# Token groups turned on chip, one convolution operation per tap, preparations and inversions regrouped

**Trace summary.** How to read it: one execution, slowest core, us unless ns; L and a number is a source line. 1 busy time by engine, 2 the same in 40 slices (tenths; PEclk the granted TensorE clock), 3 DMA queues, 4 the chain that set the end, 5 groups by cost and what they waited for, 6 DMA issues and landing times.

```text
span 1234.9 us, 16584 instructions; the slowest of 8 cores (1200.8 to 1234.9 us)
## 1 busy us (share of the span) xinstructions
PE 972.5 (79%) x6274; PEld 898.7 (73%) x6274; DVE 750.1 (61%) x1864; ACT 405.9 (33%) x734; POOL 210.3 (17%) x134
## 2 busy tenths in 40 slices
PE   1927798999977684575578788977777999949998
PEld 0315796889867674475578788877767999949998
DVE  3375899999859977693497577865542232063320
ACT  1355135657534333224233343431132111022110
POOL 0051101012024323512121323332200000000000
PEclk9966898888878896787788899998888999979999
DMA  9804325443258587868632887775559772946834
GB/s 292 273 1 134 122 72 157 130 141 113 62 144 191 146 244 202 255 196 221 143 102 84 240 269 237 229 251 178 193 159 368 261 271 75 352 187 232 293 107 154
DMA packets 143990, 231.05 MB, mean 187 GB/s; under 512 B 51567, under 2 KB 99815, under 8 KB 141863
## 3 DMA queue, kind: packets, MB, share of 16 engines
q1 hardware_dynamic: 141607, 221.60, 57.7%
q10 hardware_dynamic: 2304, 8.39, 2.2%
HBM read 204.57 MB, written 25.39 MB: 186 GB/s over the span
## 4 chain that ended last, share of the span: by engine, by line
PE 44%; DVE 22%; DMA 12%; issue 8%; SPq 7%; ACT 4%; POOL 2%; DVEq 0%; ACTq 0%; POOLq 0%
PE ps L473 8%; PE ps L1088 7%; PE ps L1092 7%; PE ps L1101 7%; DVE acc L547 5%; DMA astc<-ada_t_in 4%; DMA adac<-ada_c_in 3%; DVE acc L545 2%; SPq L775 2%; PE ps L480 2%; PE ps L1515 2%; DVE astg L370 1%; SPq L671 1%; PE ps L875 1%; PE ps L904 1%
## 5 line engine op out<-in xcount | busy, mean ns | idle before, releaser
L473 PE MATMUL ps<-pxh,wh 128*128 128x446 f32 (+1 forms) x408 | 172.3, 422 | 30.3 <-DVE pxl L1382 30.3
L547 DVE SCALAR_TENSOR_TENSOR acc<-pad,small,acc 128x132 f32<-128x132 f32 (+2 forms) x576 | 193.6, 408 | 2.0
L473 PE MATMUL ps<-pxl,wh 128*128 128x446 f32 (+1 forms) x408 | 159.0, 390 | 0.0
L473 PE MATMUL ps<-pxh,wl 128*128 128x446 f32 (+1 forms) x408 | 158.9, 389 | 0.0
L473 PEld LDWEIGHTS ps<-pxh,wh 128*128 128x128 f32 x408 | 85.6, 210 | 45.1 <-issue 26.6
L1088 PE MATMUL ps<-wide,wgu 128*128 128x148 f32 (+1 forms) x704 | 94.8, 290 | 12.7 <-DVE wide L1072 12.7
L1088 PEld LDWEIGHTS ps<-wide,wgu 128*128 128x128 f32 x704 | 90.3, 197 | 13.1 <-DVE wide L1072 13.1
L718 PE MATMUL ps<-k 128*128 128x128 f32 x240 | 43.8, 357 | 71.0 <-DVE nt L708 51.9
L359 POOL TENSOR_TENSOR wl<-wraw,wh 128x1024 fp32r<-128x1024 f32 x17 | 45.2, 2658 | 312.2 <-ACT wh L355 245.0
L718 PEld LDWEIGHTS ps<-k 128*128 128x128 f32 x240 | 41.2, 265 | 74.1 <-issue 53.7
L473 PEld LDWEIGHTS ps<-pxl,wh 128*128 128x128 f32 x408 | 85.7, 210 | 10.5 <-issue 5.7
(11 more groups left out here) (229 smaller groups left out, 1756.3 us busy)
## 6 DMA issues: line engine op xcount, KB each, us to landing
wgu<-w_units_in SPq DMA_DIRECT2D x49, 1024.0 KB, 6.1
astc<-ada_t_in SPq DMA_DIRECT2D x48, 512.0 KB, 8.1
wdn<-w_down_in SPq DMA_DIRECT2D x16, 1408.0 KB, 11.2
astg<-ada_t_in SPq DMA_DIRECT2D x32, 512.0 KB, 5.8
k<-k_scratch SPq DMA_DIRECT2D x30, 512.0 KB, 6.3
wraw<-w_units_in SPq DMA_DIRECT2D x17, 512.0 KB, 8.0
wqb<-w_units_in ACTq DMA_DIRECT2D x16, 512.0 KB, 6.4
gcr<-gc_scratch SPq DMA_DIRECT2D x15, 512.0 KB, 10.6
```

Of the source, the lines that this page charges most:

```text
L473: mm = pe.matmul(out, wt[v % 2][:, k * P:(k + 1) * P], x, start=k == 0 and n == 0, stop=k == KT - 1 and n == 2)
L547: ins = dve.scalar_tensor_tensor(a[:, o:o + w], p_[:, o + j:o + j + w], wt, a[:, o:o + w], ALU.mult, ALU.add)
```

**Timings so far.**

- runs, us: 1213.64, 1220.16, 1220.89 (median 1220.16)
- profiled execution, span of its slowest core (5), us: 1234.9
- spans of the other cores, us: 1200.8 to 1220.3
- PE, DVE, ACT, POOL busy, us: 972.5, 750.1, 405.9, 210.3
- projection's last slot, chain, out-projection on core 5, us: ends 460; 577 to 918; from 918
- chain that ended last, share of the span: PE 44%, DVE 22%, DMA 12%

**Task.**

```python
p = h @ w_in
qkv = silu(dw_conv(p[..., :3 * DN_DIM], conv_w))          # 5 taps over tokens
q, k, v = l2norm(heads[0]), l2norm(heads[1]), heads[2]     # 8 heads of 128
beta = sigmoid(gates[:2]); g = -exp(a_log) * softplus(gates[2:] + dt_bias)   # one pair per direction
# per direction (backward: on flipped tokens), chunks of tokens:
gc = cumsum(g); decay = exp(gc_i - gc_j) below the diagonal
t_mat = beta * (k k^T) * decay + I                         # inverted by blocks
# then chunk by chunk: S = S * exp(g_last) + k_dec^T (u - w S);  o = q_dec S + (q k^T * decay) v_new
```

**Patch.** Tokens stay in natural order in the slots: POOL copies each x tile's slot columns and DVE copies the reversed ones back where a flag per slot says so; flags and edge masks are made from the input in some two dozen small operations at the start, one of them on PE. With that, the convolution needs one operation per tap: tap 0 on ACT, taps 1 to 4 on DVE (L571), 1332 columns each; the k norm comes one unit earlier (LAG). The gates' running sums are made by a forward and a backward product added up in PSUM, a piece later. Lates go to 53 in the slots, five per slot, and 27 in the chain. Units are renumbered so that sets are: context, slots 4 to 7, slots 8 to 10, window. The mask is made per slot unit on POOL and added in place in one of three buffers, into which the gates' row is loaded directly. Prep 0 comes after slot 11, three preps in each of slots 12 to 15 as events after pieces and between taps, two in slot 16. Inversions go set by set in single dependent steps: set 0 in slots 14 to 16, set 1 in the window stage, sets 2 and 3 in eight steps per chain unit; sets of slots are blended by direction before and after. The window's order becomes four z units, q, four z units.

```diff
-U_CF, U_WF, U_CB, U_WB, U_S = (0, 1), (2, 3), (4, 5), (6, 7), tuple(range(8, 8 + NS))
+U_CF, U_CB, U_S, U_WF, U_WB = (0, 1), (2, 3), tuple(range(4, 4 + NS)), (11, 12), (13, 14)
 NU = 8 + NS
-SETS = [(0, 1, 2, 3), (4, 5, 6, 7), (8, 9, 10, 11), (12, 13, 14)]
+SETS = [(0, 1, 2, 3), (4, 5, 6, 7), (8, 9, 10), (11, 12, 13, 14)]
...
+BACK = {2, 3, 13, 14}
+TURNED = {0: 64, 3: 64}
+EITHER = (1, 2)
+CHAIN = [0, 1, 2, 3] + list(U_S) + [11, 13, 12, 14]
...
-LATE0 = 4 * KT
+LATE0 = KT + 45
...
-            if (v, i) == (2, 1):
+            if (v, i) == (2, 2):
                 pe.wait_ge(g_dve, G_GU)
                 nh = NU * HEADS
-                for b, m in enumerate((K_TRIF, K_TRIB, K_ONES)):
-                    mm = pe.matmul(ps[:, 7 * HALF + b * nh:7 * HALF + (b + 1) * nh], cst(m), gu_[:, :], start=True, stop=True)
+                for b, ms in enumerate(((K_TRIF, K_TRIB), (K_ONES, K_ONES))):
+                    out = ps[:, 7 * HALF + b * nh:7 * HALF + (b + 1) * nh]
+                    pe.matmul(out, cst(ms[0]), gu_[:, :], start=True, stop=False)
+                    mm = pe.matmul(out, cst(ms[1]), gb_[:, :], start=False, stop=True)
...
+        LAG = 2
...
-                if i == 2 and ev(v, 0) is not None:
-                    prep_pe(pe, ev(v, 0))
+                if i and ev(v, i - 1) is not None:
+                    prep_pe(pe, ev(v, i - 1))
...
+                act.activation(a[:, :], pad[v % 2][:, 0:CV], ACT.Copy, scale=conv_tap(kv, h, 0)).then_inc(p_tap, 1)
...
+        def proj_dve(dve, v, mid):
+            if kind(v - LAG - 1) == "k":
+                dve.wait_ge(l_rs, kidx(v - LAG - 1) + 1)
+                dve.tensor_tensor(abuf(v - LAG - 1)[:, :], abuf(v - LAG - 1)[:, :], rs[:, :], ALU.mult).then_inc(l_done, 1)
+            if kind(v - 1) not in ("k", "v"):
+                mid()
+                return
+            u = v - 1
+            kv, h = (0, u - 1) if kind(u) == "k" else (1, u - 1 - HEADS)
+            a, p_ = abuf(u), pad[u % 2]
+            dve.wait_ge(p_tap, u)
+            for j in range(1, TAPS):
+                if j == 3:
+                    mid()
+                if j > 1:
+                    dve.wait_ge(cv_self, (TAPS - 2) * (u - 1) + j - 1)
+                ins = dve.scalar_tensor_tensor(a[:, :], p_[:, j:j + CV], conv_tap(kv, h, j), a[:, :], ALU.mult, ALU.add)
+                ins.then_inc(cv_self if j < TAPS - 1 else p_conv, 1)
...
+        def k_load(sp, u):
             need(sp, s_["kk_made"], 2 * (u - 1))
...
+            sp.dma_start(v8(k1[u % 2]), kd[:, :, SRC[u]:SRC[u] + P].rearrange("h p c -> p h c")).then_inc(k_loaded[u % 2], 16)
+
+        def gcr_load(sp, u):
+            need(sp, s_["nt_made"], u - NG + 1)
+            need(sp, s_["g_incl"], wins_before(max(u - NG + 1, 0)))
+            sp.dma_start(G[u % NG][:, :], gcd[u:u + 1, :].to_broadcast([P, BW])).then_inc(gcr_loaded[u % NG], 16)
...
+                m = dirm[j % 2][:, :]
+                need(pool, s_["g_masked"], u - 1)
+                pool.tensor_scalar(m, cst(K_SD), sc(C_DIRU + 2 * j + 1), None, ALU.mult).then_inc(dir_made, 1)
+                pool.wait_ge(dir_made, 2 * j + 1)
+                pool.tensor_tensor(m, m, cst(K_SF), ALU.add).then_inc(dir_made, 1)
+                pool.wait_ge(dir_made, 2 * j + 2)
+            pool.tensor_tensor(v8(G[u % NG]), v8(G[u % NG]), m.rearrange("p (x c) -> p x c", x=1).to_broadcast([P, HEADS, P]), ALU.add).then_inc(s_["g_masked"], 1)
...
+                    if s in TURNED:
+                        o = TURNED[s]
+                        chain(dve.tensor_copy(as3(x, o), turned(b, o)))
+                        chain(dve.tensor_copy(b[o:n, :], x[o:n, :]))
+                    else:
+                        chain(dve.tensor_scalar(as3(x), turned(b), back, None, ALU.mult))
+                        chain(dve.scalar_tensor_tensor(b[0:n, :], b[0:n, :], fore, x[0:n, :], ALU.mult, ALU.add))
+                    chain(dve.memset(x[0:n, :], 0.0))
+                    chain(dve.memset(x[0:n, 0:BW:BLK + 1], 1.0))
+                elif k < BLK:
+                    j = BLK - k
+                    w = BLK - j
+                    r = t[0:n, 0:j * w].rearrange("p (r c) -> p r c", c=w)
+                    chain(dve.tensor_tensor(r, as3(b)[:, 0:j, j:j + 1].to_broadcast([n, j, w]), as3(x)[:, j:j + 1, j:BLK].to_broadcast([n, j, w]), ALU.mult))
+                    chain(dve.tensor_tensor(as3(x)[:, 0:j, j:BLK], as3(x)[:, 0:j, j:BLK], r, ALU.subtract))
+                else:
+                    if s == 1:
+                        all_stored(dve, 2 * HEADS)
+                    ins = dve.tensor_copy(as3(xt), turned(x))
+                    if s in EITHER:
+                        chain(ins)
+                        chain(dve.tensor_scalar(b[0:n, :], x[0:n, :], fore, None, ALU.mult))
+                        chain(dve.scalar_tensor_tensor(b[0:n, :], xt[0:n, :], back, b[0:n, :], ALU.mult, ALU.add))
+                        chain(dve.tensor_scalar(xt[0:n, :], xt[0:n, :], fore, None, ALU.mult))
+                        ins = dve.scalar_tensor_tensor(xt[0:n, :], x[0:n, :], back, xt[0:n, :], ALU.mult, ALU.add)
+                    ins.then_inc(s_["inv_turned"], 1)
...
-        EV_SLOT = {12: (None, 0)} | {13 + i: (1 + 2 * i, 2 + 2 * i) for i in range(4)}
-        EV_WIN = {i: 9 + i for i in range(NU - 9)}
+        EV_SLOT = {11: (None, None, 0)} | {12 + i: (1 + 3 * i, 2 + 3 * i, 3 + 3 * i) for i in range(4)} | {16: (13, 14, None)}
         ev = lambda v, e: EV_SLOT[v][e] if v in EV_SLOT else None
-        NSLOT = W_CUT + 3
-        late_slot = lambda v: range(0, KT) if v == 0 else range(KT + 3 * (v - 2), KT + 3 * (v - 1)) if 2 <= v < 10 else range(0)
-        LATE_N = [0, 0, 0, 4, 4, 4, 4, 4, 4, 4, 4, 4, 4, 4, 4]
-        INV_AT = [0, 10, 20, BLK + 1]
+        NSLOT = W_CUT + 1
+        late_slot = lambda v: range(0, KT) if v == 0 else range(KT + 5 * (v - 2), KT + 5 * (v - 1)) if 2 <= v < 11 else range(0)
+        LATE_N = [0, 0, 0, 0, 0, 2, 2, 2, 2, 2, 3, 3, 3, 4, 4]
+        INV_SLOT = {14: (0, 10), 15: (10, 22), 16: (22, BLK + 1)}
+        INV_WIN = (BLK + 1, 2 * (BLK + 1))
+        INV_N = [2 * (BLK + 1) + min(8 * n, 2 * (BLK + 1)) for n in range(16)]
...
-                if u - 1 in (3, 7):
-                    blk_load(sp, (u - 1) // 4)
+                if u in (6, 10):
+                    blk_load(sp, u // 4 - 1)
...
+            inv_store(sp, 0)
             all_stored(sp, 2 * HEADS)
             sp.wait_ge(gi_stored, 16 * len(QCOL))
             sp.wait_ge(zeroed, 4)
             for n in range(2):
-                inv_store(sp, n)
-            for n in range(2):
                 chain_load(sp, n)
-            for b in range(2, 4):
-                blk_load(sp, b)
+            blk_load(sp, 2)
+            inv_store(sp, 1)
+            blk_load(sp, 3)
...
+                pool.tensor_copy(ny[k % 2][:, SLOT0:WIN0], xsv[:, k, SLOT0:WIN0]).then_inc(x_copied, 1)
...
+                there = xsv[:, k, SLOT0:WIN0].rearrange("p (j c) -> p j c", j=NS)
+                other = ny[k % 2][:, SLOT0:WIN0].rearrange("p (j c) -> p j c", j=NS)[:, :, ::-1]
+                dve.copy_predicated(there, whole(1, SLOTW).bitcast(mybir.dt.uint32), other).then_inc(x_turned, 1)
...
+            inv_run(dve, ichain, INV_WIN[0], INV_WIN[0] + 12)
+            for i in range(0, HEADS, 2):
+                win_dve(dve, i, wchain)
+                inv_run(dve, ichain, INV_WIN[0] + 12 + 5 * (i // 2), INV_WIN[0] + 17 + 5 * (i // 2))
+            inv_run(dve, ichain, INV_WIN[0] + 32, INV_WIN[1])
```

453 lines of the change are left out of this document (225 added, 228 removed).

**Forecast.** DVE, on core 5 also PE, was taken to bound the early slots, waits the middle, PE the tail. Stage ends of 335, 455, 517 and 820 plus a tail of 317 gave 1137, forecast 1140 us, range 1095 to 1190.

**Outcome.** The edit saved 3.8% of the run time.

The changed kernel takes 1175.17 us (median of four runs, 1170.55 to 1209.31), the kernel before 1220.53 beside it. The ratio is 0.962, its interval 0.957 to 0.967: 3.8% faster, 45 us, inside the range, but little more than half of the 80 that were forecast. Some executions are some per cent longer, with one die's cores at a lower granted clock (the 1209.31 is one); the ratios leave them out, and stages are read from one profiled execution of each kernel. The cores of the profiled execution lie close together; the slowest is core 1.

The account below looks back on a forecast made before the run.

Parts of the forecast that it names:

- Opening and gates: Start and unit 2: copies and turns add 2 us (0.5 to 5); PE's gates wait shrinks by 6, leaving 1.
- Slots 3 to 10: Projection k slots: DVE 16.6 plus POOL collisions, 18 to 19, taken as 18.8 us a slot; saves 3 in all.
- rival 1: Projection slots run at 17.1 us, at full clock with the fifth load under 5 us; total 1125, chance 0.16.
- Prep 0: After slot 11: stall for the last k head and products together 7 us; stall bounds 1 and 9.
- Slots 12 to 16: Slots with 14 preps and set 0's inversion: 120 us in all, bounds 105 and 140, ending at 455.
- rival 4: Preps get no denser, 13.3 us each through store, load, mask, exp, product: +66, total 1206, chance 0.08.
- Rival 5: Masks stretch beside inversion, each prep's loop growing from 13.3 to 18.2 us: +135, total 1275, chance 0.04.
- rival 2: Granted clock stays at 0.81 in slots 12 to 16: 2.1 us more per slot, total 1151, chance 0.13.
- Rival 3: POOL and DVE block each other in slots 14 and 15, 2.2 us per POOL operation: +18, total 1158, chance 0.14.
- Window stage: From PE's last slot to the chain: slot 16's DVE rest, set 1, q convolution and tail, 62 us (50 to 75).
- Chain: From 341 to 303 us: block wait -15.4, late loads -35, single-step inversion and other work +12; bounds 285 and 325.
- Tail: From the out-projection's start to the end, PE-bound: unchanged at 317 us.

Follow-up runs that it names:

- a1: Changed kernel with a slot's late-weight loads issued ahead of its v store on SP; ratio 0.970 to the kernel before.
- b1: Changed kernel with the 62 inversion steps of sets 2 and 3 left out of the chain (output wrong); chain 281.0 us, median core's end 1122.6.
- c2: Changed kernel with a1, a2 (first mask before weight split), a3 (block loads spread), b2, and v store and weight load behind the next slot's first event; 1132.69 us, 0.927.
- c3: c2 without POOL's inclusive decays of the last three units (output wrong); slot 16 at 31.6 us, median core's end 1119.4.
- a4: Changed kernel with set 0's inversion moved from slots 14 to 16 to the head of the window stage; ratio 0.978 to the kernel before.
- b4: Changed kernel with lates distributed as before, three a slot and four a chain unit; 1194.11 us, ratio 0.979.
- b2: Changed kernel with sets 2 and 3 inverted in alternating steps in units 1 to 3, both stored after unit 4's loads; 1158.6 us, ratio 0.943.

**Why the prediction was right and wrong, by its steps.**

The total came out inside the range in part by luck. Unit 12 started 20 us ahead of the forecast, since slots 3 to 10 went by a rival and not by its own reckoning, and slots 12 to 16 and the chain took 52 more than forecast; without those 20 the sum stands at 1189, at the end of the range (1190). Two of the prediction's own signs went against it: chain units after the fourth took 21 to 26 us where over 22 was to show it wrong, and the out-projection began at 853, not at 800 to 845. Late loads are also still on the chain of waits (5.9% of its stretch from 529 to 853 on core 1).

**Opening and gates: right.** The first matmul comes 1.1 us later on the median core (2 predicted, bounds 0.5 and 5). A copy on POOL takes 0.96, just under the lower bound of 1.07, and a turn on DVE 1.53; the two make 2.5 a tile, between the 2 and 5.2 given. PE's wait for the gates is 1.2, predicted 1.

**Slots 3 to 10: the size missed; rival 1 happened.** The step was DVE's slot of 16.6 with a fifth late that loads in 5.8 behind the first, "18 to 19" with collisions. A slot takes 16.81, against 17.1 in the rival. That DVE's own 16.6 lies near it is chance, since PE sets the slot. An operation of the convolution takes 1.61 in the median (1.56 predicted), and its collisions are there (mean 1.94). What failed is the fifth load. In DVE's timeline the first and the fifth late of a slot are

```profile
218.57 1.21 DVE L384 CUSTOM_DVE_ANT_0 astg<-astg,srow 128x1024 f32<-128x1024 f32 x1
...
223.38 1.23 DVE L384 CUSTOM_DVE_ANT_0 astg<-astg,srow 128x1024 f32<-128x1024 f32 x1 [0.15 <-DMA astg<-ada_t_in]
```

The fifth load lands 3.6 us after the first late gave its buffer free, where 5.8 + 0.5 were reckoned, and the three lates between hide all of it but 0.15. Then PE is the bound, and at full clock. Core 5's 0.81 is shown by no core of the kernel after in these slots. PE ends unit 11 at 302.8 where 328 was predicted: core 5 had been 6 behind the median core, slot 3 starts 7 earlier, and nine slots shorter by 2.1 make 19; 334.7 - 32 = 303.

**Prep 0: 12.6 instead of 7.** Its wait of 9.28 lies past its upper bound of 9 for the stall, the products took 3.5. a1 shows one cause on SP, the v store, for 4 us of it.

**Slots 12 to 16: the step that failed most.** The sum 21 + 21.5 + 28 + 29 + 21 = 120 (bounds 105 and 140) priced each slot by PE's or DVE's work, and added SP's block loads in two. Measured: 147.7 on the median core, 151 on core 1, and slots 12 and 13, which hold no step of the inversion and a block load only in slot 13's last 3 us, take 31 and 27. What the chain of waits shows there is the loop of a prep through queues that run in order: nt is stored, k and the gates' row are loaded behind a v store and a weight load on SP, the mask stands behind a weight split on POOL that itself waits for ACT. One prep now takes 151 / 14 = 10.8 us, against 13.3 before, where the forecast came to 120 / 14 = 8.6: rival 4 named this loop, priced at no improvement, and about half of it happened. Rival 5 did not: a mask takes 2.5 in the mean, before 3.05. Nor does rival 2 explain it: the granted clock is 0.85 in this stretch, but PE is busy only 112 of 152 us. The table shows it by removal: the queue edits together give 17, or 13 if b1's 143.6 is taken as the sum without an edit. So about 13 to 17 of the excess of 24 to 28 is shown to be the order in the queues of SP and POOL; the rest in c2 is 5 in slot 12, of which no run shows the cause, and 11 in slot 16, less 6 in slots 14 and 15. Slot 16's 21 left out the last steps of set 0, which the diff puts there, and c3's chain of waits passes through them; that part is read from a chain, not tried.

**Rival 3, POOL and DVE block each other: its price right, its place in part.** At 215.03 an operation of the convolution takes 3.62 while a weight split runs on POOL from 213.63, itself 3.61 long where others take 2.35 to 2.65. DVE's timeline:

```profile
215.03 3.62 DVE L571 SCALAR_TENSOR_TENSOR acc<-pad,small,acc 128x1332 f32<-128x1332 f32 x1
```

And POOL's:

```profile
213.63 3.61 POOL L373 TENSOR_TENSOR wl<-wraw,wh 128x1024 fp32r<-128x1024 f32 x1 [13.22 <-ACT wh L369]
```

The loss is 2.0 on DVE (2.2 in the prediction) and about 1 on POOL. The Trainium skill ("SBUF — State Buffer", section "SBUF: two separate sides") has such operations exclude one another for the whole instruction, and the trace agrees: the convolution, 1.6 long alone, ends 1.4 us after the split. In the k slots this stays hidden, since PE is the bound; in the chain it did not. In slot 14, where it was priced at 8.8, core 1's four convolution operations take 1.6 each and no step of the inversion starts. In slot 15 such meetings cost DVE some 7 us (two convolution operations of 2.33 and 3.59, two steps of 2.39 and 2.44), and DVE is busy 31.7 of its 34.7 us there.

**Window stage: the number right, by two misses that cancel.** 62 predicted, 62.7 measured. On core 1 set 1's work on DVE takes 30 us (32 priced) and the q convolution 11.7 (12). But DVE's rest of slot 16 is 16 us and not 8, since 16 of set 0's 62 operations and its turn are still to come, and the wait ahead of the end of the q norms is 2.7 and not 10.9. DVE's groups from 467 to 529 us:

```profile
L780 DVE TENSOR_TENSOR outer<-blk,inv 128x192 f32<-128x192 f32 (+7 forms) x8 | 4.3, 543 | 0.3
L781 DVE TENSOR_TENSOR inv<-inv,outer 128x192 f32<-128x192 f32 (+7 forms) x8 | 2.3, 282 | 0.3
L654 DVE SCALAR_TENSOR_TENSOR zq<-zq,pad 128x1184 f32<-128x1184 f32 x1 | 1.4, 1393 | 2.7 <-ACT pad L635 2.7
```

That part of set 0 was in the window already is also why a4, which puts all of it there, adds 22 us and not the 32 of set 1's term.

**Chain: right in what it removed, two terms mis-sized.** The wait for blkb went, and so did 24 of 35.0 us of late loads (10.6 stayed, from unit 5 on). For the lates as a whole b4 measures 23; the full 35 wasn't to be had. The term "+12 on the path" for inversion in single steps was a difference from the alternating steps of the kernel before; b2, which alternates them again, measures 20 for it, the moved stores included. These two make 12 + 8 = 20 of the 21 by which core 1's 324 passes the 303; what part of the 341 that the sum began from was core 5's own (the median core had 334.5) is not taken apart. b1's 39 is another quantity, all that the steps of sets 2 and 3 cost. The term counted operations at 0.39 against gaps, and left out what a step does around it: PE's gap ahead of the product on Y, that product at half the clock, and a step that meets POOL's work.

**Tail: right**, 316 for 317.

**What to carry to other kernels.**

Where no engine is full, price a stage by the loop that one piece of work runs through (store, load, mask, exponential, product), with each queue's other entries standing in it, and not by the largest busy sum. Here the changes of order, made together, gave about the sum of what each gave alone, none of them more than 5.5 us; the last, the v store, was tried only on top of the others. A change that makes an engine's work shorter pays at once where that engine is full (24 us here until unit 12, for one operation per tap). Small dependent steps between an engine's urgent operations are not hidden by its idle time: here they cost 39 us on the path, and half of that when they stood in few units with two sequences alternating, their stores moved with them.

**What the runs showed of the hardware.**

- From 205 to 285 us all eight cores show PE busy 80.00 of 80 us at a granted clock of 1.00, where before core 5 showed 0.81 with PE less busy (140.8 of 145). In this execution a full PE on every core did not lower the clock.
- On core 1 PE's five waits for Y of 4.2 to 5.7 us in the chain cost more than their length: the product behind each took 3.78 us, at half the clock where it was read (0.50), and 2.05 in b1's units 5 to 10, behind waits of 0.5 to 0.8.
- Sixteen small block loads held SP's queue for 13.5 us, about 0.85 each, where before they took 10.59.
- An operation of the inversion of some 0.4 us takes 2.46 beside a POOL operation of 2.35: here a meeting costs a small operation five times its length.
- c3's window stage took 56.7 where all others with set 0 in the slots took 62 to 67; it left out work on POOL ahead of the window, and why the window is shorter was not followed up.
